# Turning v and the attention probabilities on VectorE with transfers, in place of TensorE

## What was changed

VectorE turns squares of 32 by 32: it turns each square within its 32 partitions. Transfers through scratch tensors in DRAM then put the squares in the partitions where they belong. For each pair SyncE issues 9 stores to DRAM and 20 moves back (4 of v, 16 of probabilities), between its loads of weight panels. ScalarE makes one copy of v that puts its squares in order. The value matmuls read the probabilities in runs of 32 elements. The parts of the diff that only rename or merge semaphores, clear the squares that are never written and shift the buffers are left out.

```diff
+            def load(m, slot):
+                sp.wait_ge(w_lo_ready, m - 1)
+                sp.dma_start(raw[slot][:, :], w_in[bass.ds(m, 1)].rearrange("a p n -> (a p) n")) \
+                    .then_inc(w_loaded[slot], 16)
+
+            def store_turned(i, qt, count):
+                sp.wait_ge(turned, 9 * i + count)
+                for head in range(2):
+                    sp.dma_start(probs_dram[head][:, :, qt, :], turned_p[head][:, qt, :].rearrange("k (g x) -> k g x", g=QT)) \
+                        .then_inc(turned_stored, 16)
+
+            def move_turned(first, end):
+                for head in range(2):
+                    to = probs_t[head].rearrange("k (p t x) -> k p t x", p=QT, t=QT)[:, :, first:end, :] \
+                        .rearrange("k p t x -> k p (t x)")
+                    rows = probs_dram[head].rearrange("(p k) g t x -> k p g t x", p=QT)[:, :, :, first:end, :] \
+                        .rearrange("k p g t x -> k p g (t x)")
+                    for g in range(QT):
+                        sp.dma_start(to[32 * g:32 * g + 32], rows[:, :, g, :]).then_inc(probs_moved, 16)
+
+            load(2, 0)
+            with sp.Fori(0, PAIRS) as i:
+                load(4 * i + 3, 1)
+                load(4 * i + 4, 0)
+                store_turned(i, 0, 2)
+                store_turned(i, 1, 4)
+                sp.wait_ge(turned, 9 * i + 5)
+                sp.dma_start(v_dram, turned_v.rearrange("k (g x) -> k g x", g=QT)).then_inc(turned_stored, 16)
+                store_turned(i, 2, 7)
+                sp.wait_ge(turned_stored, 16 * 9 * i + 16 * 7)
+                rows = v_dram.rearrange("(p k) g x -> k p g x", p=QT)
+                for g in range(QT):
+                    sp.dma_start(v_raw[32 * g:32 * g + 32, :].rearrange("k (p x) -> k p x", p=QT), rows[:, :, g, :]) \
+                        .then_inc(v_moved, 16)
+                move_turned(0, 3)
+                load(4 * i + 5, 1)
+                store_turned(i, 3, 9)
+                sp.wait_ge(turned_stored, 16 * 9 * i + 16 * 9)
+                move_turned(3, 4)
+                load(4 * i + 6, 0)
...
-                def turn_v():
-                    pe.wait_ge(bank_free[2], 2 * i + 2)
-                    for t in range(QT):
-                        mm = pe.transpose(aux[2][:, t * P:(t + 1) * P], v_s[:, t * P:(t + 1) * P], ident[:, :])
-                    mm.then_inc(t_done, 1)
-
-                def turn_probs(n):
-                    head, j = n % 2, n // 2
-                    if n < 2:
-                        pe.wait_ge(probs_ready, 8 * i + 7 + head)
-                    if n >= 1:
-                        pe.wait_ge(t_read, 9 * i + n)
-                    bank = aux[0 if n % 2 == 0 else 2]
-                    for qt in range(j, QT):
-                        mm = pe.transpose(bank[:, qt * P:(qt + 1) * P], probs[head][:, qt, j * P:(j + 1) * P], ident[:, :])
-                    mm.then_inc(t_done, 1)
-
                 def values():
-                    pe.wait_ge(t_read, 9 * i + 9)
+                    pe.wait_ge(v_ready, i + 1)
+                    pe.wait_ge(probs_moved, 16 * 16 * i + 16 * 16)
                     pe.wait_ge(b_lo_ready, i + 1)
                     for j in range(QT):
                         for head in range(2):
                             hp = slice(HEAD * head, HEAD * head + HEAD)
                             mm = pe.matmul(aux[3][hp, j * P:S], v_n[:, j * P + HEAD * head:j * P + HEAD * head + HEAD],
-                                           probs_t[head][:, j, j * P:S], start=(j == 0), stop=(j == QT - 1))
+                                           probs_by[head][:, j, j:QT, :, :], start=(j == 0), stop=(j == QT - 1))
                     mm.then_inc(pv_done, 2)
...
-                for n in range(9):
-                    third(5 + n // 3, n % 3)
-                    for m in turned_behind[n]:
-                        turn_probs(m)
+                g(5), g(6), g(7)
                 values()
...
-                act.wait_ge(t_done, 9 * i + 1)
-                act.activation(v_n, aux[2][:, :], ACT.Copy).then_inc(t_read, 1)
-                for n in range(GH):
-                    turned(n)
-                    if n == 3:
-                        round_weights(i, P_PAIR + 4, 4, 6, 8)
+                act.wait_ge(v_moved, 16 * QT * i + 16 * QT)
+                act.activation(v_n.rearrange("k (c p e) -> k c p e", c=QT, p=QT),
+                               v_raw.rearrange("k (p c e) -> k c p e", p=QT, c=QT), ACT.Copy).then_inc(v_ready, 1)
+                round_weights(i, P_PAIR + 4, 4, 6, 8)
...
                     if qt == 3:
                         store(3, chunk(pool_x, i))
+                        dve.wait_ge(bank_free[2], 2 * i + 2)
+                        dve.transpose(turned_v.rearrange("q (g c e) -> q c g e", g=QT, c=QT),
+                                      v_s.rearrange("q (c g e) -> q c g e", c=QT, g=QT)).then_inc(turned, 1)
...
+                        for head in range(2):
+                            u = 2 * qt - 2 + head
+                            dve.wait_ge(probs_ready, 8 * i + u + 1)
+                            dve.transpose(turned_p[head][:, qt - 1, :].rearrange("k (g j e) -> k j g e", g=QT, j=QT)[:, 0:qt, :, :],
+                                          probs[head][:, qt - 1, 0:n].rearrange("q (j g e) -> q j g e", j=qt, g=QT)) \
+                                .then_inc(turned, 1)
```

More of the change, by code:

```diff
@@ L155, in build @@
         pool_x = arena[:, 16:20, :]
-        probs = [arena[:, 20:24, :], scratch[:, 4:8, :]]
-        probs_t = [arena[:, 24:28, :], scratch[:, 12:16, :]]
+        probs = [arena[:, 21:25, :], scratch[:, 4:8, :]]
+        turned_p = [arena[:, 20:24, :], scratch[:, 3:7, :]]
+        probs_t = [arena[:, 25:29, :].rearrange("k t n -> k (t n)"), scratch[:, 12:16, :].rearrange("k t n -> k (t n)")]
+        probs_by = [of.rearrange("k (p t j e) -> k j t p e", p=QT, t=QT, j=QT) for of in probs_t]
         y_attn = arena[:, 20:28, :]
[L159 to L162, removed]
+        q_s = arena[:, 29, :]
+        k_s = arena[:, 30, :]
+        v_s = arena[:, 31, :]
         win = [arena[:, 28, :], arena[:, 29, :]]
@@ L166, in build @@
         sq_acc = acc31[:, 0, :]
+        turned_v, v_raw = tmp[:, 0, :], tmp[:, 1, :]
         first_sq = arena[:, 0:8, :]
@@ L202, in build @@
         dist = nc.alloc_sbuf_tensor_at("dist", [P, S], F32, offset=dist_at)
+        v_n = row_b[:, 1, :]
         row_pair = [acc31, row_b, seg_pair]
         seg = [row_pair[hh // 2 % 3][:, hh % 2, :] for hh in range(GH)]
+        v_dram = nc.dram_tensor("v_turned_rows", [P, QT, P], F32, kind="Internal").ap()
+        probs_dram = [nc.dram_tensor(f"probs_turned_rows{head}", [P, QT, QT, P], F32, kind="Internal").ap()
+                      for head in range(2)]
         cum_dram = nc.dram_tensor("cum_rows", [SSM_HEADS, S], F32, kind="Internal").ap()
@@ L249, in build @@
         consts = sem("consts")
-        const_step = sem("const_step")
         dve_consts = sem("dve_consts")
@@ L270, in build @@
         probs_ready = sem("probs_ready")
-        t_done = sem("t_done")
-        t_read = sem("t_read")
+        turned = sem("turned")
+        turned_stored = sem("turned_stored")
+        probs_moved = sem("probs_moved")
+        v_moved = sem("v_moved")
+        v_ready = sem("v_ready")
         pv_done = sem("pv_done")
@@ L296, in build @@
         da_ready = sem("da_ready")
-        abs_ready = sem("abs_ready")
         exp_dt_ready = sem("exp_dt_ready")
@@ L364, in build @@
         gc_ready = sem("gc_ready")
-        gs_ready = sem("gs_ready")
         ssm_step = sem("ssm_step")
@@ L420, in _ @@
+            load(4 * PAIRS + 3, 1)
+            with sp.Fori(2 * PAIRS + 2, P_END // 2) as i:
+                load(2 * i, 0)
+                load(2 * i + 1, 1)
             if P_END % 2:
@@ L431, in _ @@
         def _(pool):
-            pool.memset(ones[:, :], 1.0).then_inc(const_step, 1)
-            pool.wait_ge(const_step, 1)
+            pool.memset(ones[:, :], 1.0).then_inc(consts, 1)
+            pool.wait_ge(consts, 1)
             pool.affine_select(out=ident[:, :], in_=ones[:, :], compare_op=ALU.is_equal, fill=0.0, base=0,
@@ L437, in _ @@
             pool.iota(dist[:, :], [[-1, S]], base=S - P, channel_multiplier=1,
-                      allow_small_or_imprecise_dtypes=True).then_inc(const_step, 1)
-            pool.wait_ge(const_step, 2)
+                      allow_small_or_imprecise_dtypes=True).then_inc(consts, 1)
+            pool.wait_ge(consts, 3)
             pool.affine_select(out=dist[:, :], in_=dist[:, :], compare_op=ALU.is_ge, fill=MASKED, base=S - P,
@@ L446, in _ @@
                                pattern=[[1, P]], channel_multiplier=-1).then_inc(consts, 1)
+            for of in turned_p:
+                pool.memset(of[:, 0:3, :], 0.0).then_inc(consts, 1)
             def low_parts(i, s, pieces=range(LOW_PIECES), rounded=None):
@@ L573, in spread @@
```

(23 more changed lines are left out.)

## What the kernel has to compute

```python
s = q @ k.T / 8 - slope[head] * distance      # 512 x 512, masked above the diagonal
p = exp(s - s.max(axis=1))                    # a query on each row
p = p / p.sum(axis=1)
y = p @ v                                     # 512 x 64
```

## The kernel as it stood

| | before |
|---|---|
| time, median of 3 runs | 1696.14 us (1695.92 to 1697.41) |
| span of the profiled execution | 1694.9 us |
| TensorE matmul busy | 1684.5 us, 99% |
| VectorE busy | 874.7 us, 52% |
| ScalarE busy | 706.1 us, 42% |
| GpSimd busy | 793.1 us, 47% |
| chain of waits, by engine | PE 98% |
| granted TensorE clock, first 221 us | 1.00 |
| the four pairs of heads | about 0 to 221 us of the span |

### Profiler output for the unedited kernel

How to read it: one execution, slowest core, us unless ns; L and a number is a source line. 1 busy time by engine, 2 the same in 40 slices (tenths; PEclk the granted TensorE clock), 3 DMA queues, 4 the chain that set the end, 5 groups by cost and what they waited for, 6 DMA issues and landing times.

```text
span 1694.9 us, 21874 instructions
## 1 busy us (share of the span) xinstructions
PE 1684.5 (99%) x7963; PEld 1374.6 (81%) x7963; DVE 874.7 (52%) x1365; ACT 706.1 (42%) x977; POOL 793.1 (47%) x605
## 2 busy tenths in 40 slices
PE   9999999999999999999999999999999999999998
PEld 7777778788888888888878888788888888888887
DVE  6234374563616167797897878863355511101113
ACT  5333364431313134456464554784424422222232
POOL 2434354444545455543434344444545544654453
PEclk9999999999999999999999999999999999999999
DMA  5222222274636342233222332222222222332232
GB/s 187 99 75 74 74 104 82 81 261 157 229 117 225 122 151 100 93 106 125 100 100 101 117 104 99 99 75 99 76 99 100 76 98 99 129 127 91 99 124 100
DMA packets 32540, 193.84 MB, mean 114 GB/s; under 512 B 3648, under 2 KB 5696, under 8 KB 13792
## 3 DMA queue, kind: packets, MB, share of 16 engines
q1 hardware_dynamic: 25376, 158.89, 26.5%
q10 hardware_dynamic: 7104, 34.15, 5.8%
HBM read 190.86 MB, written 2.16 MB: 114 GB/s over the span
## 4 chain that ended last, share of the span: by engine, by line
PE 98%; DMA 0%; DVE 0%; ACT 0%; SPq 0%; issue 0%; DVEq 0%
PE gemm_bank L511 25%; PE gemm_bank L504 25%; PE gemm_bank L505 25%; PE gemm_bank L542 4%; PE gemm_bank L558 4%; PE gemm_bank L551 3%; PE gemm_bank L546 1%; PE gemm_bank L789 1%; PE aux_bank L975 1%; PE aux_bank L655 1%; PE aux_bank L980 1%; PE aux_bank L960 1%; PE aux_bank L681 1%; PE aux_bank L672 1%; DMA w_raw<-weights_dram 0%; PE aux_bank L953 0%
## 5 line engine op out<-in xcount | busy, mean ns | idle before, releaser
L454 POOL TENSOR_TENSOR w_lo<-w_raw,w_hi 128x512 fp32r<-128x512 f32 x580 | 771.5, 1362 | 881.6 <-ACT w_hi L1259 870.4
L504 PE MATMUL gemm_bank<-a_hi,w_hi 128*128 128x512 f32 x1008 | 402.6, 399 | 0.0
L505 PE MATMUL gemm_bank<-a_lo,w_hi 128*128 128x512 f32 x1008 | 393.2, 390 | 0.0
L1259 ACT ACTIVATE w_hi<-w_raw 128x2048 fp32r<-128x2048 f32 x145 | 276.5, 1907 | 187.1 <-PE gemm_bank L511 122.7
L504 PE MATMUL gemm_bank<-b_hi,w_hi 128*128 128x512 f32 x688 | 267.8, 389 | 0.0
L505 PE MATMUL gemm_bank<-b_lo,w_hi 128*128 128x512 f32 x688 | 267.7, 389 | 0.0
L511 PE MATMUL gemm_bank<-a_hi,w_lo 128*128 128x512 f32 x1024 | 258.7, 395 | 0.0
L511 PEld LDWEIGHTS gemm_bank<-a_hi,w_lo 128*128 128x128 f32 x1024 | 190.2, 188 | 45.0 <-issue 6.2
L504 PEld LDWEIGHTS gemm_bank<-a_hi,w_hi 128*128 128x128 f32 x1008 | 189.3, 188 | 43.9 <-issue 5.6
L505 PEld LDWEIGHTS gemm_bank<-a_lo,w_hi 128*128 128x128 f32 x1008 | 189.4, 188 | 39.4 <-issue 1.9
L2161 DVE SCALAR_TENSOR_TENSOR aux_bank<-scratch,gcol,aux_bank 128x511 f32<-128x511 f32 (+15 forms) x240 | 165.8, 734 | 14.2 <-ACT aux_bank L1485 11.9
(11 more groups left out here) (414 smaller groups left out, 2133.4 us busy)
## 6 DMA issues: line engine op xcount, KB each, us to landing
w_raw<-weights_dram SPq DMA_DIRECT2D x146, 1024.0 KB, 4.7
arena<-ada_dram ACTq DMA_DIRECT2D x32, 768.0 KB, 4.7
acc<-cum_rows ACTq DMA_DIRECT2D x8, 512.0 KB, 3.7
h<-x_t_dram SPq DMA_DIRECT2D x8, 256.0 KB, 5.9
row_b<-cum_rows ACTq DMA_DIRECT2D x4, 512.0 KB, 4.8
scratch<-cum_rows ACTq DMA_DIRECT2D x4, 512.0 KB, 4.2
out_t_dram<-a_raw SPq DMA_DIRECT2D x7, 256.0 KB, 2.2
w_raw<-weights_dram SPq DMA_DIRECT2D x4, 256.0 KB, 5.2
```

Source lines behind the costliest of these rows:

```text
L454: ins = pool.tensor_tensor(wlo[s][:, w], raw[s][:, w], whi[s][:, w].bitcast(F32), ALU.subtract)
L504: pe.matmul(gemm_bank[bank][:, :], whi[slot][:, w], hi[:, k, :], start=(n == 0), stop=False)
L505: pe.matmul(gemm_bank[bank][:, :], whi[slot][:, w], lo[:, k, :], start=False, stop=False)
L1259: act.activation(whi[panel % 2][:, :], raw[panel % 2][:, :], ACT.Copy).then_inc(w_hi_ready, 1)
```

## On the chip

New time over old: 1.0236, so slower.

| | before | after |
|---|---|---|
| time, median | 1696.03 us (4 runs) | 1736.28 us (4 runs) |
| ratio | | 1.0236, 95% interval 1.0224 to 1.0248 |
| span of the profiled execution | 1694.9 us | 1735.6 us |
| TensorE matmul busy | 1684.5 us | 1684.1 us |
| stretch of the four pairs of heads | about 0 to 221 us | about 0 to 261 us |

The account below looks back on a forecast made before the run. TensorE was taken to bound the stage, its matmuls 98% of the chain of waits. Waits of 16 to 20 us against 11 us gained made it about 6 us slower: 1702 us, 8 times in 10 between 1687 and 1715.

Parts of the forecast that it names:

- the gain: TensorE, each pair of heads: removing 24 turns saves 2.8 us a pair, 11 us over four pairs.
- the mechanism of the first part: SyncE's queue: twelve moves (5.4 us to issue) and a 1 MB weight load precede the last stores; TensorE waits.
- the time in which the last stores land: End of SyncE's round, second pair: weight load 4.7 us to landing, last two stores behind it land near 109.5.
- the last eight moves: After the last stores: 3.6 us to issue and about 2 to land, ending near 115.
- the clock was not in the sum: Value matmuls on TensorE: taken to stay at 2.30 us, with no term for a lower clock.
- one wait stood for four: TensorE before the value matmuls: wait of some 4 to 5 us a pair, 16 to 20 us in all.
- The strongest way to the other side: Before the value matmuls: squares in place before 110, nothing waits, 11 us kept, 1685 us; faster by over 0.2%: 0.28.

## Review

### Why the prediction was right in its direction and wrong in its size

The prediction was slower by 6 us, 1702 us in a range of 1687 to 1715. Measured were 1736.28 us, against 1696.03 before.

**The main cause.** TensorE waits at the end of each of the four pairs of heads until the last squares have gone to DRAM and come back, and its clock falls while it waits. The probabilities of a pair travel in four blocks of 128 queries. The last block comes late because its two stores are issued behind the moves of the first three (1.5 MB) and a weight load (1 MB), and land only 8.1 to 9.8 us after their issue, where an undisturbed store of that size took 2.9. The wait was 13.18, 10.31, 8.55 and 8.86 us, 40.9 us together. The value matmuls behind it took 3.92, 4.53, 4.54 and 4.54 us, 17.5 us where the kernel without transfers needs 9.2 (2.30 or 2.31 each): 8.3 us more. The first matmuls of the work that follows took 2.2 us more. That makes 51.4 us, and with the transfers left out the kernel took 1685.04 us, 51.2 us less than with them. Against before, the 11.6 us that the turns had cost TensorE come off: 40 us are left.

**Right: the gain.** The turns were priced at 0.11 us each and 0.59 us for those of v, 11 us over four pairs. The kernel without transfers, with VectorE doing the turns, was 11.6 us faster than before. VectorE's added work and the reading in runs of 32 elements cost nothing.

**Right: the mechanism of the first part.** The prediction said that the last stores would be issued late, behind twelve moves (four of v, eight of the first three blocks of squares) and a weight load, and that TensorE would wait for what comes after them. The trace shows this. The moves were issued every 0.47 us (0.45 forecast), and in the second pair the last square was ready 12.9 us before TensorE's last tile ended, where some 11 to 12 were forecast.

**Wrong: the time in which the last stores land.** The prediction had them land near 109.5, that is about 5 us after they were issued and 0.6 us before TensorE's last tile ends; it counted the moves of the first three blocks with their time of issuing alone and put only the weight load ahead of the stores. In the second pair they landed 9.76 us after issue and 5.0 us behind the tile. What followed them was sized rightly: the last eight moves took 5.3 us from there, where 5.6 were forecast. The prediction itself named a 256 KB load that took 8.3 us behind other loads, but used about 5; with 8.3 its own sum would give a wait of about 8 us a pair and a kernel some 20 us slower (an estimate). With the load taken from ahead of the stores they landed in 6.83 us and the kernel took 1723.08 us, 13.2 us less; with the first three blocks' moves left out as well (in pairs two to four) in 3.0 us, and the kernel took 1699.07 us, another 24.0 us less. So the 1.5 MB of these moves, which the prediction had put at their time of issuing, is the larger part. Each row of these moves is 1.5 KB. In the 5.8 us before TensorE's wait in the second pair the DMA share was 1.07 at 240 GB/s, while a weight load alone in before ran at 317 GB/s with a share of 0.95. The two windows, changed kernel and kernel before:

```profile
116.79:122.60 5.81, 5.81 (x26) 4.51 (x24) 0.69 (x1) 0.00 (x0) 5.03 (x4) 1.00 1.07 240
```

```profile
96.00:99.00 3.00, 3.00 (x18) 2.52 (x17) 0.34 (x1) 0.94 (x2) 0.00 (x0) 1.00 0.95 317
```

The engines were full and moved fewer bytes. Issuing the moves from ScalarE's queue, with the load behind, brought the stores out 3.8 us sooner against the end of TensorE's last tile, but they took 9.70 us to land and not 6.83; the kernel took 1718.23 us, 4.9 us less than with the moves in SyncE's queue. This agrees with the Trainium skill, DMA: Bandwidth & Descriptors, section "Issuing engines are not separate DMA queues", which says that transfers started by any engine end up on the same 16 DMA engines. How much of the lower rate is due to the length of the rows, and how much to reads and writes of DRAM together, no run here separates. Nor was it tried to move fewer bytes: of the twelve squares of 128x128 that the first three blocks have for each head, six lie above the diagonal, and the value matmuls don't read them.

**Wrong: the clock was not in the sum.** The prediction took the value matmuls as unchanged at 2.30 us. The granted clock was 0.64 over the idle stretch of the second pair and 0.50, the lower of its two levels (1.2 GHz), in the value matmuls behind it; it was back at 1.00 within the matmuls that follow (0.83 over the first 4.6 us of them, then 1.00). The slower value matmuls and the slower matmuls behind them are 10.5 us of the 51. It was shown by filling the wait with 36 matmuls that nothing needs: in the two pairs where under 1 us of idle time was left, the value matmuls took 2.38 and 2.37 us at 1.00, and the whole kernel was 6.9 us faster. The Trainium skill, TensorE: Matmul & The Clock Gate, section "What's actually happening", puts it that the default state is throttled and activity releases the throttle. The trace agrees: 0.50 over the last 4.9 us of the idle stretch, and 1.00 again within the matmuls behind it.

**Wrong: one wait stood for four.** The sum was made for the second pair and multiplied by four. The first pair waited 13.18 us, and the trace shows why. Its last square was turned at 48.56, 9.3 us before TensorE's last tile ended at 57.86, where the second pair had 12.9 us. Its last store went out 1.0 us before the end of the tile, that of the second pair 4.8 us before. Landing was about as slow, 8.8 us. VectorE's last turn and SyncE's issues in the first pair (start us, us, engine, line):

```profile
47.89 0.67 DVE L1898 STREAM_TRANSPOSE scratch<-scratch 128x512 f32<-128x512 f32 x1
...
56.88 0.63 SPq L429 DMA_DIRECT2D probs_turned_rows<-scratch  x1
65.74 1.74 SPq L439 DMA_DIRECT2D arena<-probs_turned_rows  x4
```

**The strongest way to the other side.** The case for a faster kernel (all 11 us kept, 1685 us) needed the last squares in place before TensorE's last tile ended. With the moves of the first three blocks left out this is what happened in pairs two to four, without a wait; with all the bytes in, no order of issue and no choice of queue that was tried left TensorE less than 4.7 us of waiting in any pair.

### What to carry to other kernels

Work taken off the bounding engine is a gain only if what replaces it arrives in time: write down when the last piece lands, with every byte still in flight on the DMA engines ahead of it, and not only when it is issued. A round trip through DRAM that must begin with the last result of a stage is held up by bulk moves and prefetches issued shortly before, so put those behind it, and don't expect much of a second queue where the DMA share is already 1: here it gave 4.9 us, where leaving the moves out in three of the four pairs gave 24.0. To the price of a wait on TensorE add that of the lower clock behind it: here about 2.6 us for each wait of 9 to 13 us, the mean of four.

### What the runs showed of the hardware that was not expected

- VectorE's turn of 128x512 fp32 in squares of 32 by 32 took 0.67 to 0.71 us, little more than a 128x512 addition from PSUM (0.65 to 0.69 us).
- TensorE's value matmuls that read fp32 in runs of 32 elements took 2.31 us for the sixteen, where with runs of 128 elements or more they took 2.30.
- An idle time of 2.31 us on TensorE was followed by value matmuls of 4.07 us at a clock of 0.57; 0.74 us of idle time left it at 1.00.
- A store of 256 KB of squares landed after 2.9 us where little was in flight, and the same store after 9.76 us with 1.5 MB of moves and 1 MB of weights issued in the 5 us ahead of it. In that pair the store also took SyncE 2.04 us to issue; in the other three the last store took 0.63 to 0.69 us to issue and landed as late or nearly so (8.1 to 8.8 us).
